# Moving 48 small modulation products to other stages of a three-block transformer kernel

## The diff under test

The order in which weights are loaded is separated from the order in which they lie in memory (TILES). In each of the two first blocks the 24 modulation columns leave the convolution with band attention (8), the `out` chunks (8) and the `down` chunks (8). Eight are made in the gates, one after each `yc` chunk, and sixteen in the feed-forward network, one after each `up` chunk with j from 1 to 16. The matrix products, their number and their sizes stay.

```diff
+def load_order():
+    out, l = [], 0
+    for name in TILES:
+        if name[0] == "ada":
+            continue
+        out.append(name)
+        if name[0] == "yc":
+            out.append(("ada", 24 * name[1] + name[2]))
+        elif name[0] == "up" and 1 <= name[2] <= ADA_FFN:      # ADA_FFN = 2 * KT = 16
+            out.append(("ada", 24 * name[1] + KT + name[2] - 1))
+    return out
+STREAM = load_order()
...
 # tensor_program
     def convolution(l, i):
-            state["late"] = lambda pair=pair: modulate(l * 24 + pair)
...
     def gates(l):
             whole(chunk(("yc", l, j), m.UH, m.UL))
+            state["late"] = lambda j=j: modulate(l * 24 + j)
+        late()
...
     def out_of_mixers(l):
-            state["late"] = lambda o=o: modulate(l * 24 + KT + o)
-        late()
         mean_of_out(2 * l)
...
     def ffn(l):
             whole(chunk(("up", l, j), m.HH, m.HL))
+            if j <= ADA_FFN:
+                state["late"] = lambda j=j: modulate(l * 24 + KT + j - 1)
...
     def down(l):
-            state["late"] = lambda o=o: modulate(l * 24 + 2 * KT + o)
-        late()
         mean_of_out(2 * l + 1)
...
 # pool_program (vector_program's `modulated` moves in the same way)
             e.tensor_tensor(m.CV[:, 0:S], m.CV[:, 0:S], m.RX, ALU.mult)...("conv", l, pair)
-            modulation(l * 24 + pair)
+        for j in range(KT):
+            modulation(l * 24 + j)
         open_sum(2 * l)
         for o in range(KT):
-            modulation(l * 24 + KT + o)
             if o < KT - 1:
                 add_square_of_out(2 * l, o)
         add_squares_of_x(2 * l + 1)
...
             e.wait_ge(*c.at("silu_in", l, j))
             e.tensor_tensor(sil, sil, m.RX, ALU.mult)...("silu", l, j)
+            if 1 <= j <= ADA_FFN:
+                modulation(l * 24 + KT + j - 1)
         open_sum(2 * l + 1)
         for o in range(KT):
-            modulation(l * 24 + 2 * KT + o)
             if o < KT - 1:
                 add_square_of_out(2 * l + 1, o)
...
 # sync_program
-        e.dma_start(m.WR[:, r, :, :], m.d["weights"][place])...
+        e.dma_start(m.WR[:, r, :, :], m.d["weights"][TILE[name]])...
```

More of the change, by code:

```diff
@@ L27 @@
 TABLES = {"sigmoid": 2, "ln_exp": 6, "silu": 18}
-STREAM = []
+TILES = []
 for _l in range(LAYERS):
-    STREAM += [("k", _l, t) for t in range(2)] + [("v", _l, t) for t in range(2)] + [("q", _l, j) for j in range(KT)]
+    TILES += [("k", _l, t) for t in range(2)] + [("v", _l, t) for t in range(2)] + [("q", _l, j) for j in range(KT)]
     for _j in range(KT):
-        STREAM += [("cc", _l, _j), ("cx", _l, _j), ("cb", _l, _j), ("ada", _l * 24 + _j)]
+        TILES += [("cc", _l, _j), ("cx", _l, _j), ("cb", _l, _j), ("ada", _l * 24 + _j)]
@@ L36 @@
     for _j in range(KT):
-        STREAM += [("ga", _l, _j), ("gb", _l, _j), ("ya", _l, _j), ("yc", _l, _j)]
+        TILES += [("ga", _l, _j), ("gb", _l, _j), ("ya", _l, _j), ("yc", _l, _j)]
     for _j in range(KT):
-        STREAM += [("out", _l, _j), ("ada", _l * 24 + KT + _j)]
+        TILES += [("out", _l, _j), ("ada", _l * 24 + KT + _j)]
     for _j in range(FT):
-        STREAM += [("gate", _l, _j), ("up", _l, _j)]
+        TILES += [("gate", _l, _j), ("up", _l, _j)]
     for _j in range(KT):
-        STREAM += [("down", _l, _j, k) for k in range(3)] + [("ada", _l * 24 + 2 * KT + _j)]
+        TILES += [("down", _l, _j, k) for k in range(3)] + [("ada", _l * 24 + 2 * KT + _j)]
@@ L44 @@
 for _m in range(3):
[L45 to L48, removed]
+    TILES += [("z", 4 * _m + j) for j in range(4)] + [("v2", 2 * _m + j) for j in range(2)]
+TILES += [("z", 12 + j) for j in range(4)] + [("kvc",), ("v2", 6), ("fg",)]
+TILES += [("phi", j) for j in range(4)]
+TILES += [("mixed", j) for j in range(KT)]
@@ L49 @@
 for _j in range(FT):
-    STREAM += [("gate2", _j), ("val2", _j)]
+    TILES += [("gate2", _j), ("val2", _j)]
 for _j in range(KT):
-    STREAM += [("down2", _j, k) for k in range(3)]
-NCH = len(STREAM) + 1
+    TILES += [("down2", _j, k) for k in range(3)]
+NCH = len(TILES) + 1
+TILE = {name: i for i, name in enumerate(TILES)}
+ADA_FFN = 2 * KT
+def load_order():
[9 more added lines that the diff above has]
+    return out
@@ L1276, in cut_u @@
             *c.up("u_lo", ("u", l, pair)))
-    def after_conv(l, pair):
-        modulated(l * 24 + pair)
-        cut_u(l, pair)
     def convolution(l, i):
@@ L1286, in convolution @@
             yield from chunk(("cb", l, pair), lambda: conv_out(l, pair))
-            state["late"] = lambda pair=pair: after_conv(l, pair)
+            state["late"] = lambda pair=pair: cut_u(l, pair)
     def keep_probabilities(at, w, hd, k):
@@ L1374, in gates @@
             whole(chunk(("yc", l, j), lambda: mixed(l, j)))
+            state["late"] = lambda j=j: modulated(l * 24 + j)
+        late()
     def copy_out(r, o, *name):
@@ L1403, in out_of_mixers @@
             whole(chunk(("out", l, o), lambda: copy_out(2 * l, o, "out", l, o)))
-            state["late"] = lambda o=o: modulated(l * 24 + KT + o)
-        late()
         add_out(2 * l, lambda k: m.small("g_post_mix", l * KT + k), lambda k: m.small("g_pre_ffn", l * KT + k),
@@ L1434, in ffn @@
             whole(chunk(("up", l, j), lambda: ffn_up(l, j)))
+            if j <= ADA_FFN:
+                state["late"] = lambda j=j: modulated(l * 24 + KT + j - 1)
     def down(l):
@@ L1440, in down @@
             whole(chunk(("down", l, o, 2), lambda: copy_out(2 * l + 1, o, "down", l, o, 2), nk=FT - 2 * KT))
-            state["late"] = lambda o=o: modulated(l * 24 + 2 * KT + o)
-        late()
         add_out(2 * l + 1, lambda k: m.small("g_post_ffn", l * KT + k))
@@ L1474, in write_h @@
         lo(KT - 1)
-    e.wait_ge(*c.at("misc_free", "mod", 47))
+    e.wait_ge(*c.at("misc_free", "mod", 24 + KT + ADA_FFN - 1))
     e.tensor_tensor(m.MOD[:, :], m.MOD[:, :], m.small("ada_b", 0, 48), ALU.add).then_inc(*c.up("mod", ("mod",)))
@@ L1911, in load @@
                 e.wait_ge(*c.at("lo", N[before]))
-        e.dma_start(m.WR[:, r, :, :], m.d["weights"][place]).then_inc(*c.up(f"landed{r}", ("landed", place), by=16))
+        e.dma_start(m.WR[:, r, :, :], m.d["weights"][TILE[name]]).then_inc(*c.up(f"landed{r}", ("landed", place), by=16))
     e.dma_start(m.SM[:, :], m.d["small"]).then_inc(*c.up("ld_small", ("loaded", "small"), by=16))
```

## The computation

```python
for l in range(2):                        # first_block
    h = rms_norm(x, g_pre_mix[l]); z = h @ w_in[l]
    q, k, v, cb, cc, cx, ga, gb = split(z)
    y_attn = band_attention(rope(q), rope(k), v, attn_sink[l]) @ w_attn_proj[l]
    y_conv = (cb * short_conv(cc * cx, conv_w[l])) @ w_conv_proj[l]
    mix = (sigmoid(ga) * y_attn + sigmoid(gb) * y_conv) @ w_out[l]
    x = x + rms_norm(mix, g_post_mix[l])
    h = rms_norm(x, g_pre_ffn[l])
    f = (silu(h @ w_gate[l]) * (h @ w_up[l])) @ w_down[l]
    x = x + rms_norm(f, g_post_ffn[l])
...
mod = silu(c) @ ada_w + ada_b             # 6 * 1024 columns, first used by the third block
```

## Where the time went without the edit

| | |
|---|---|
| median of 3 runs | 2964.51 us (2964.02 to 2966.21) |
| the profiled execution | 2968.7 us, span 2966.9 us |
| TensorE (PE) busy | 2662.8 us, 90% |
| VectorE (DVE) busy | 1423.5 us, 48% |
| ScalarE (ACT) busy | 915.2 us, 31% |
| GpSimd (POOL) busy | 464.1 us, 16% |
| mean granted TensorE clock | 0.935 |
| HBM read | 238.12 MB, 81 GB/s over the span |

### Profiler output for the unedited kernel

The page is one execution under the profiler, slowest core; times in us unless marked ns, Lnnn a source line. Parts: engine busy times, 40 slices in busy tenths (PEclk is TensorE's granted clock), DMA queues, the critical chain, the costliest instruction groups (busy, mean ns, idle before and its releaser), DMA issues.

```text
span 2966.9 us, 29363 instructions
## 1 busy us (share of the span) xinstructions
PE 2662.8 (90%) x11093; PEld 2069.2 (70%) x11093; DVE 1423.5 (48%) x2442; ACT 915.2 (31%) x1521; POOL 464.1 (16%) x339
## 2 busy tenths in 40 slices
PE   7998999979999698899996999978986777899999
PEld 5666688758888576667874888855773444678887
DVE  4666644354433556664445344344334655455542
ACT  3233322232222223332223222223233434333321
POOL 1011200621124202110025111440000000100000
PEclk9999999989999899999998999988976777999999
DMA  3221233323334221212332333433220000123332
GB/s 135 65 64 57 71 101 97 126 69 99 94 107 141 71 78 57 71 57 85 100 102 97 99 93 100 129 106 108 86 64 0 0 1 1 57 80 98 100 110 89
DMA packets 67210, 242.15 MB, mean 82 GB/s; under 512 B 7510, under 2 KB 7766, under 8 KB 67072
## 3 DMA queue, kind: packets, MB, share of 16 engines
q1 hardware_dynamic: 65088, 234.44, 24.9%
q0 software_dynamic: 832, 3.75, 0.4%
q10 hardware_dynamic: 1152, 2.10, 0.2%
HBM read 238.12 MB, written 2.13 MB: 81 GB/s over the span
## 4 chain that ended last, share of the span: by engine, by line
PE 80%; DVE 11%; POOL 4%; ACT 3%; issue 2%; DMA 0%; POOLq 0%; DVEq 0%; ACTq 0%
PE bank L355 22%; PE bank L357 22%; PE bank L356 22%; PE bank L447 3%; PE bank L459 2%; PE bank L438 2%; PE bank L664 1%; POOL WR L1845 1%; DVE WL L1161 1%; DVE SCR L1388 1%; DVE xT L1391 1%; PE bank L635 1%; PE bank L621 1%; PE bank L388 1%; DVE TG L1325 1%
## 5 line engine op out<-in xcount | busy, mean ns | idle before, releaser
L355 PE MATMUL bank<-HH,WH 128*128 128x512 f32 x2088 | 906.0, 434 | 95.3 <-DVE HL L1185 67.2
L357 PE MATMUL bank<-HH,WL 128*128 128x512 f32 x2088 | 826.8, 396 | 0.0
L356 PE MATMUL bank<-HL,WH 128*128 128x512 f32 x2088 | 826.5, 396 | 0.0
L1161 DVE TENSOR_TENSOR WL<-WR,WH 128x1024 fp32r<-128x1024 f32 x393 | 491.9, 1252 | 397.0 <-ACT WH L734 397.0
L734 ACT ACTIVATE WH<-WR 128x1024 fp32r<-128x1024 f32 x393 | 414.4, 1055 | 673.2 <-PE bank L357 643.1
L355 PEld LDWEIGHTS bank<-HH,WH 128*128 128x128 f32 x2088 | 399.9, 192 | 209.8 <-issue 75.5
L356 PEld LDWEIGHTS bank<-HL,WH 128*128 128x128 f32 x2088 | 400.7, 192 | 94.6 <-issue 11.4
L357 PEld LDWEIGHTS bank<-HH,WL 128*128 128x128 f32 x2088 | 399.1, 191 | 86.5
L355 PE MATMUL bank<-FH,WH 128*128 128x512 f32 x528 | 206.6, 391 | 0.0
L357 PE MATMUL bank<-FH,WL 128*128 128x512 f32 x528 | 205.7, 390 | 0.0
L356 PE MATMUL bank<-FL,WH 128*128 128x512 f32 x528 | 205.5, 389 | 0.0
(11 more groups left out here) (298 smaller groups left out, 3277.1 us busy)
## 6 DMA issues: line engine op xcount, KB each, us to landing
WR<-in_weights SPq DMA_DIRECT2D x441, 512.0 KB, 3.5
xT<-in_x SPq DMA_DIRECT2D x8, 256.0 KB, 5.5
out_x<-xT ACTq DMA_DIRECT2D x8, 256.0 KB, 2.0
WINN<-bias_vectors POOLq DMA_DIRECT2D x1, 1824.0 KB, 8.1
WIND<-bias_vectors POOLq DMA_DIRECT2D x1, 1024.0 KB, 11.8
AUX<-in_aux SPq DMA_DIRECT2D x1, 768.0 KB, 8.2
AUX<-in_aux POOLq DMA_DIRECT2D x1, 384.5 KB, 3.6
WIND<-bias_vectors POOLq DMA_DIRECT2D x1, 256.0 KB, 11.7
```

Of the source, the lines that this page charges most:

```text
L355: e.matmul(bank, hi, hi_x[:, k0 + k, :], start=first and k == 0, stop=False)
L356: e.matmul(bank, hi, lo_x[:, k0 + k, :], start=False, stop=False)
L357: mm = e.matmul(bank, lo, hi_x[:, k0 + k, :], start=False, stop=last and k == nk - 1)
L1161: e.tensor_tensor(m.WL[:, s, :, :], m.WR[:, r, :, :], m.WH[:, s, :, :].bitcast(F32), ALU.subtract).then_inc(*c.up("split_lo", ("lo", n)))
```

## Forecast, written ahead of the run

The prediction took TensorE to bound the kernel wherever the change acts. From 2964.5 us it added 77 for feed-forward stalls and took off 17 for `out` and band attention: 3024 us, 8 times in 10 between 2996 and 3046.

## Measured

The kernel now needs 1.1% more time.

The change makes the kernel slower: 2997.57 us, median of 4 runs (2993.26 to 3000.91), against 2964.27 us before (4 runs, 2962.96 to 2966.21). The ratio is 1.0106, with a 95% interval from 1.0094 to 1.0119, so 33 us were lost where 60 had been forecast.

A forecast was written before the change was run, and what follows sets the result against it.

The forecast's parts named there:

- 77 us for TensorE standing in the feed-forward stage: Feed-forward stage: TensorE stands still for GpSimd's last addition, 16 times in each layer, 32 x 2.4 us, 77 us lost.
- 14 for the `out` stage: `out` stage: TensorE's 6.7 us wait for the modulation's last addition goes, about 7 us a layer, 14 us gained in all.
- The stall: Feed-forward stage: last addition expected at 716.6, TensorE asking at 714.2 or just before, so about 2.4 us of standing each time.
- the credit in band attention: Band attention: some 3 us gained, an estimate, for fewer small matmuls and less GpSimd work beside VectorE.
- The gates: Gates: eight columns taken for nothing, since GpSimd has no other work there and can start as a tile lands.
- The ring doesn't bind: Feed-forward weight buffers: the modulation tile's buffer comes free some 4 us before the next chunk end, so no cost.
- The rival: Feed-forward stage: modulation ready before its small matmul, only out waits vanish, about 2948 us; faster by over 0.2% had chance 0.06.

## Afterwards

### Why the prediction was right in its direction and too high in its size

The forecast was 3024 us: 77 us for TensorE standing in the feed-forward stage, less 14 for the `out` stage and 3 for band attention. The kernel took 2997.6 us.

**The main cause of the loss was named and is shown.** The change makes the kernel slower, 2997.6 us against 2964.3, because of 16 columns a layer in the feed-forward stage. GpSimd's program may touch a column's tile only behind the product after silu, so its last addition ends 4.9 us after that product, while TensorE wants it six matmuls into the next gate chunk. TensorE waited 32 times, 1.82 us each, 58.1 us in all. With the column put ahead of that product in GpSimd's program, and nothing else changed from the kernel after, it took 2915.7 us, 82 us less, and the feed-forward stage fell from 273.7 to 231.9 us in the first layer (229.3 before the change). The instructions, which use the same memory port as before, and the tiles in the ring were the same. It was the place in GpSimd's order and not the amount of work. GpSimd and VectorE holding each other at that port had a small part in it: the last addition took 0.78 us and not 0.46, which is 0.3 of the 1.8 us.

**The stall was 1.8 us and not 2.4.** The forecast let VectorE's split (the subtraction that makes WL) start first and hold GpSimd's last addition for a microsecond, to 5.6 us behind the silu product. When TensorE asks, it had right: 3.2 us behind that product. In the trace GpSimd's second addition had started first (717.18), and it was mostly VectorE that stood: the subtraction ahead of its split took 1.23 us instead of 0.69 and the split 1.47 instead of 1.23, while GpSimd's last addition took 0.78 instead of 0.46. The Trainium skill, page "SBUF — State Buffer", section "Who interferes with whom", says that a GpSimd instruction that reads this memory and a VectorE instruction with two inputs in it exclude each other at a shared port, and that whoever issues first has the port for its whole instruction. The trace agrees: each of the three overlaps one of the other engine that had started before it, and is 0.54, 0.24 and 0.32 us longer.

**But a stall costs more than its wait.** A column lengthened the period by 2.28 us (13.16 against 10.88), which is the wait of 1.82 and the small matmul with TensorE's restart. Sixteen of them make 36.5 us a layer, and the stage grew by 44.4. The rest is the clock: the granted clock of the stage fell from 0.99 to 0.96, and after some of the waits, four in the first layer, the granted clock was 0.51 for 3.5 us, with matmuls 0.43 us apart and not 0.23 (the lower of the two levels of 1.2 and 2.4 GHz). A period with such a stretch took 14.8 us and not 13.2, so four add 6.4 us; and the stretch at half clock that both kernels have at the start of the stage is 3 us longer, which is the last 1.5. So the feed-forward stage cost 89 us in both layers, against 77 in the forecast: a stall too long, times a price too low.

**The step that failed is the credit in band attention: 3 us forecast, 45 measured.** The forecast priced the eight columns there by fewer small matmuls and a little less GpSimd work beside VectorE. TensorE showed next to no wait for the columns themselves (0.3 us in the stage). The loss stood under another name. GpSimd's work on a column fell on VectorE's three multiplications of the probabilities by the reciprocal, which took 3.95 us instead of 1.0; TensorE waited 2.35 us for them, four times a layer, and behind each its clock stood at or near half speed for several microseconds (0.50 from 129.6 to 136 us of the trace). With all the columns left where they were before, and GpSimd only held back until VectorE was through, the band stage took 239.9 instead of 260.9 us, with the clock at 1.00, and the kernel 2923.1 us. About half of the 21 us were waits and the rest went with the clock. The three slow instructions and the stage's clock of 0.95 both stand in the trace of before, and the forecast used neither.

**The out stage gave 27 us and not 14.** The forecast took only the waits, 6.7 us a layer. The stage shrank by 13.6, in which eight small matmuls with their restarts went too, and the clock, which between the first and the last `out` chunk rose from 0.96 to 1.00.

**The gates were not free: +18 us, forecast 0.** The forecast looked at GpSimd, which had time, and not at VectorE beside it. Beside GpSimd VectorE's subtraction that makes ML, the low part of the mixed activations, took 1.21 us on the mean instead of 0.69, and the addition in front of it 1.47 instead of 0.69. The split that follows came late, and TensorE waited for it eight times a layer, 4.7 us in the first and 5.4 in the second (0.4 before). The rest, some 4 us a layer, holds the eight small matmuls and was not taken apart. With only the band's columns moved to the gates, the gates took 183.4 us against 174.8 and the kernel 2941.0 us, so the gates' loss shows there without the rest of the change.

**"The ring doesn't bind" was true only while TensorE stood.** With the small matmul asked for one chunk later, the waits for it were gone and the kernel was at 2964.1 us, where these waits alone had promised 2920. The buffer of a column tile is reloaded only after its last addition; the load takes 3.5 us, ScalarE's split waits for it, its silu stands behind the split, and the silu product behind that. This loop takes 12.8 us, where TensorE needs 10.9. That the column's late start feeds both brakes is shown by the kernel with the column ahead of the silu product (2915.7 us): in its feed-forward stage neither TensorE's wait for the column nor ScalarE's for a load is left.

Net: the forecast's terms were +77 and -17 us. Measured, by stages and in both layers, are +89 (feed-forward), +18 (gates), -45 (band), -27 (out), and -3 in the rest, the down stages among it. That is 32 us, the difference of the two spans. The direction was right because the mechanism of the largest term was right. The size, 60 us forecast and 33 measured, was missed in what the vacated stages gave back, 75 us and not 17; the receiving stages took 30 us more than forecast and hid half of that error. It was luck, two errors of opposite sign, that 2997.6 us still lies in the stated range of 2996 to 3046. The rival, that the column is ready in time, was priced at 2948 us with only the `out` stage's waits gone; with the column ahead of the silu product that case was made, and it took 2915.7 us, the largest part of the difference being the same credit in band attention.

### What to carry to other kernels

Before moving side work to an engine with long gaps, look at what stands in front of it in that engine's own order, and compare when its last instruction ends with when the first consumer asks, and when its buffer is needed again. And price what leaves a stage by the instructions that ran slower beside it and by the clock of the stage, not by the waits that carry its name. Here 21 us a layer hung under a wait for VectorE, and holding GpSimd back brought nearly all of it without moving a column.

### What was unexpected of the hardware

- In the kernel before, TensorE waited 1.69 us, worked for 2 us, waited 2.35 us, and 0.8 us after it had gone on the granted clock fell from 1.00 to 0.50 and stayed there to 136.4 us, nearly 7 us. It fell at 129.6, ahead of the next wait, of 1.94 us. With GpSimd held, waits of 1.68 and 1.47 us at these places left it at 1.00. The waits of 1.82 us in the feed-forward periods brought a fall only in some of them, for 3.5 us, which cost 1.6 us each. The Trainium skill, page "TensorE: Matmul & The Clock Gate", section "What's actually happening", gives the two levels and says that the clock goes by recent activity; the trace agrees, with full and half speed as the levels seen.
- Small GpSimd instructions in a chain can hold VectorE for much longer than any one of them: three multiplications that took 1.01 us in all took 3.95 us beside GpSimd instructions of 1.90 and 1.26 us. The first waited for the one and, as it looks, a later one for the other.
- Work of GpSimd beside VectorE need not cost TensorE anything. With the column ahead of the silu product both engines have the same instructions as after the change, and the feed-forward stage is within 6 us of its length without any column.
